# Smaller leading weight transfers and 32-wide block products in an eight-core encoder layer

**Trace summary.** The page is one execution under the profiler, slowest core; times in us unless marked ns, Lnnn a source line. Parts: engine busy times, 40 slices in busy tenths (PEclk is TensorE's granted clock), DMA queues, the critical chain, the costliest instruction groups (busy, mean ns, idle before and its releaser), DMA issues.

```text
span 481.5 us, 7779 instructions; the slowest of 8 cores (476.7 to 481.5 us)
## 1 busy us (share of the span) xinstructions
PE 468.3 (97%) x3287; PEld 432.6 (90%) x3287; DVE 188.2 (39%) x300; ACT 181.5 (38%) x336; POOL 67.8 (14%) x98
## 2 busy tenths in 40 slices
PE   5999999999999999999999999999999999999995
PEld 5998888698988999978887989998999999999994
DVE  0885110085867975374575463115301111000001
ACT  2984111275686857543433345333411111001011
POOL 0002100021112221300121221220311111100000
PEclk9799999999999999999999999999999999999998
DMA  7944231013212202161001349999998888888001
GB/s 170 309 165 131 108 133 44 5 57 95 69 44 88 52 36 89 49 215 44 18 27 45 96 133 263 311 339 299 335 325 272 269 272 272 260 275 277 35 1 49
DMA packets 21523, 73.20 MB, mean 152 GB/s; under 512 B 2528, under 2 KB 3872, under 8 KB 21488
## 3 DMA queue, kind: packets, MB, share of 16 engines
q1 hardware_dynamic: 19504, 65.98, 42.7%
q0 software_dynamic: 1984, 6.72, 4.6%
HBM read 69.90 MB, written 2.75 MB: 151 GB/s over the span
## 4 chain that ended last, share of the span: by engine, by line
PE 92%; DVE 3%; DMA 2%; ACT 2%; issue 1%; SPq 0%; DVEq 0%; ACTq 0%
PE PS L699 37%; PE PS L686 7%; PE PS L687 7%; PE PS L688 7%; PE PS L736 6%; PE PS L737 6%; PE PS L738 6%; DMA sbuf_xs<-xT 2%; PE PS L876 2%; PE PS L843 2%; PE PS L731 2%; PE PS L861 2%; PE PS L930 1%; PE PS L942 1%; PE PS L1066 1%; ACT sbuf_lf L1134 1%
## 5 line engine op out<-in xcount | busy, mean ns | idle before, releaser
L699 PE MATMUL PS<-sbuf_hc,sbuf_raw 128*128 128x144 f32 x572 | 71.0, 286 | 0.1
L699 PEld LDWEIGHTS PS<-sbuf_hc,sbuf_raw 128*128 128x128 f32 x572 | 70.5, 190 | 0.3 <-ACT sbuf_hc L1134 0.3
L686 PE MATMUL PS<-sbuf_H,sbuf_w_hi 128*128 128x352 f32 (+1 forms) x192 | 64.4, 336 | 4.5 <-DVE sbuf_H L1413 4.5
L699 PE MATMUL PS<-sbuf_u,sbuf_raw 128*128 128x144 f32 x512 | 63.0, 286 | 0.0
L699 PEld LDWEIGHTS PS<-sbuf_u,sbuf_raw 128*128 128x128 f32 x512 | 62.9, 190 | 0.0
L687 PE MATMUL PS<-sbuf_H,sbuf_w_hi 128*128 128x352 f32 (+1 forms) x192 | 62.8, 327 | 0.0
L688 PE MATMUL PS<-sbuf_H,sbuf_w_lo 128*128 128x352 f32 (+1 forms) x192 | 62.6, 326 | 0.0
L686 PEld LDWEIGHTS PS<-sbuf_H,sbuf_w_hi 128*128 128x128 f32 x192 | 37.0, 193 | 8.2 <-issue 7.0
L688 PEld LDWEIGHTS PS<-sbuf_H,sbuf_w_lo 128*128 128x128 f32 x192 | 37.1, 193 | 0.0
L687 PEld LDWEIGHTS PS<-sbuf_H,sbuf_w_hi 128*128 128x128 f32 x192 | 37.1, 193 | 0.0
L1134 ACT ACTIVATE sbuf_sqc<-sbuf_h_own 128x144 f32<-128x144 f32 x24 | 7.7, 323 | 73.3 <-DVE sbuf_h_own L1648 58.5
(11 more groups left out here) (263 smaller groups left out, 818.2 us busy)
## 6 DMA issues: line engine op xcount, KB each, us to landing
sbuf_raw<-w SPq DMA_DIRECT2D x114, 512.0 KB, 5.6
sbuf_xs<-xT SPq DMA_DIRECT2D x8, 520.0 KB, 11.2
sbuf_xm<-memT POOLq DMA_DIRECT2D x1, 1024.0 KB, 8.9
sbuf_raw<-w SPq DMA_DIRECT2D x2, 320.0 KB, 9.5
sbuf_h_own<-xT POOLq DMA_DIRECT2D x1, 576.0 KB, 5.5
sbuf_sk<-sk POOLq DMA_DIRECT2D x1, 512.0 KB, 6.1
sbuf_sv<-sv POOLq DMA_DIRECT2D x1, 512.0 KB, 6.6
sbuf_otok<-lvl POOLq DMA_DIRECT2D x1, 512.0 KB, 7.2
```

What stands on the lines that cost most here:

```text
L686: pe.matmul(out, w[0], x[0], start=first, stop=False)
L699: last = pe.matmul(out, raw[raw_of(u)][:, b * P:(b + 1) * P], x[:, first + n, :], start=first + n == 0, stop=first + n == (of or len(block ...
```

**Old kernel.**

| what | value |
|---|---|
| three timed runs | 482.51 us median, 481.39 to 499.26 |
| profiled execution | 483.34 us, span of the slowest core 481.5 us |
| spans of the eight cores | 476.7 to 481.5 us |
| TensorE (PE) busy | 468.3 us, 97% |
| VectorE, ScalarE, GpSimd busy | 188.2, 181.5, 67.8 us |
| mean granted TensorE clock, slowest core | 0.990 |
| transfers from 6 to 12 us | 282 GB/s |
| TensorE idle before its first real product | 4.53 us |
| TensorE idle between 275 and 300 us | 1.18 us, ended by VectorE (DVE) at 280.89 us |

**Task.**

```python
# projection of the normed input, stick-breaking attention and an HGRN2 recurrence side by side
proj = rmsnorm(x, norm_mix) @ w_in
# HGRN2, inside a chunk: keys s act on queries t >= s with a decay; a state comes in from before
o_inter = jnp.einsum('blhk,bhkv->blhv', qc * jnp.exp(cum), s)
scores  = jnp.einsum('bthk,bshk,btshk->bths', qc, kc, decay)
o_intra = jnp.einsum('bths,bshv->bthv', scores, vc)
s_new   = jnp.exp(last)[..., None] * s + jnp.einsum('bshk,bshv->bhkv', kc * jnp.exp(last[:, None] - cum), vc)
# output projection, 4-head cross-attention into 256 memory tokens, squared-ReLU MLP, final norm
p  = jax.nn.softmax(qm @ mem_k * 128 ** -0.5)
om = jnp.einsum('bhqm,bmhd->bqhd', p, mem_v)
```

**Modification.** The leading weights come as one transfer of 128 columns of both K units, then the first input block, then one of 256 columns, then the second block. The squares of the input blocks 1 and 2 are added on GpSimd in place of VectorE. Level products are made only for the blocks in which a pair can fall. The sample's products put 32 frames' worth of columns on the weight side, write four heads to four groups of 32 partitions, and are transposed afterwards. The state product of the sample moves behind the cross-attention values. The last stores are of 1, 3 and 4 blocks in place of 2, 3 and 3, and four warm products fewer are made.

```diff
-LAST_ROWS = (slice(0, 2), slice(2, 5), slice(5, 8))
+LAST_ROWS = (slice(0, 1), slice(1, 4), slice(4, 8))
-    steps += [("warm",), ("k_first", 0), ("k_first", 1)]
-    for kb in range(2):
-        steps += [("xsplit", kb), ("second", kb)]
+    steps += [("warm",), ("k_lead", 0), ("xsplit", 0), ("second", 0), ("k_lead", 1), ("xsplit", 1), ("second", 1)]
...
+K_LEADS = (slice(0, P), slice(P, K_FIRST))
...
-            for i, u in enumerate(FIRST_TWO):
-                sp.dma_start(raw[raw_of(u)][:, 0:K_FIRST], a["w"][u][:, 0:K_FIRST]).then_inc(S[f"kf_in{i}"], 16)
             for kb in range(KB):
+                if kb < len(K_LEADS):
+                    c = K_LEADS[kb]
+                    sp.dma_start(raw_a[:, 0:2, c], a["w"][0:2, :, c].rearrange("u p c -> p u c")).then_inc(S[f"kf_in{kb}"], 16)
                 sp.dma_start(xs[:, kb, :], a["xT"][kb]).then_inc(x_in[kb], 16)
...
-                for _ in range(24):
+                for _ in range(20):
...
@@ GpSimd @@
+            def xsq(kb):
+                if kb in (1, 2):
+                    pool.wait_ge(S["x_sq"], kb + 1)
...
+                    pool.tensor_tensor(SQ[:, 0, :], SQ[:, 0, :], sqx(kb), ALU.add).then_inc(S["x_early"], 1)
...
@@ level, TensorE @@
                 for h in range(HEADS):
-                    cols = slice(h * OWN, (h + 1) * OWN)
-                    last = pe.matmul(PS[:, 2 + n % 2, cols], k[:, cols], q[:, cols], start=True, stop=True)
-                if n == 0 or LEVELS[n - 1] < NQ:
-                    last = pe.matmul(PS[0:HEADS * NQ, 4 + n % 2, 0:HEADS * NQ], k[:, OWP:OW], q[:, OWP:OW],
-                                     start=True, stop=True)
+                    if m == 64:
+                        keys, at = slice(h * OWN, h * OWN + m), slice(h * OWN + m, (h + 1) * OWN)
+                        last = pe.matmul(PS[0:m, 2 + n % 2, at], k[:, keys], q[:, at], start=True, stop=True)
+                        continue
+                    for b in range(0, 4, 2 if m == 32 else 1):
+                        t = h * OWN + 32 * b
+                        at = t + 32 if m == 32 else t
+                        last = pe.matmul(PS[32 * b:32 * b + 32, 2 + n % 2, at:at + 32], k[:, t:t + 32], q[:, at:at + 32],
+                                         start=True, stop=True)
+                if n == 0 or m < NQ:
+                    for b in range(HEADS * NQ // 32):
+                        at = slice(32 * b, 32 * b + 32)
+                        t = slice(OWP + 32 * b, OWP + 32 * b + 32)
+                        last = pe.matmul(PS[at, 4 + n % 2, at], k[:, t], q[:, t], start=True, stop=True)
...
@@ hg_out, TensorE @@
-                hg_out_sample(0)
+                for h in range(HEADS):
+                    at = sample_window(h)
+                    pe.matmul(PS[32 * h:32 * h + 32, 6, 0:P], AS[0:HEADS * NQ, at:at + 32], IM[0:HEADS * NQ, h, :],
+                              start=True, stop=False)
+                for h in range(HEADS):
+                    at = OWP + sample_window(h)
+                    last = pe.matmul(PS[32 * h:32 * h + 32, 6, 0:P], QO[:, at:at + 32], S0[:, h, :],
+                                     start=False, stop=True)
+                last.then_inc(S["hg_o"], 1)
             def hg_out_rest():
-                hg_out_sample(2).then_inc(S["hg_o"], 1)
+                pe.wait_ge(S["hg_oc"], 1)
+                pe.transpose(PS[:, 6, P:2 * P], DD[:, 0:P], ident).then_inc(S["hg_o"], 1)
...
-                pe.matmul(PS[:, 1, :], KdS, IM[0:HEADS * NQ, :, :].rearrange("p h c -> p (h c)"),
+            def hg_end_sample():
+                pe.matmul(PS[:, 0, :], KdS, IM[0:HEADS * NQ, :, :].rearrange("p h c -> p (h c)"),
                           start=True, stop=True).then_inc(S["hg_kd2"], 1)
...
@@ cross_values, TensorE @@
+                if b == 2:
                     for t in range(2):
+                        for h in range(HEADS):
+                            last = pe.matmul(PS[32 * h:32 * h + 32, 2, 0:P], cpT[:, HEADS, t * P + 32 * h:t * P + 32 * h + 32],
+                                             cmv[:, t, h * P:(h + 1) * P], start=t == 0, stop=t == 1)
...
             cross_values(1)
+            pe.wait_ge(S["cr_o"], 2)
+            pe.transpose(PS[:, 6, 0:P], cp[:, 0, 0:P], ident).then_inc(S["cr_av"], 1)
+            hg_end_sample()
...
-                    pe.wait_ge(S["cr_o"], 2)
-                    pe.wait_ge(S["hg_send"], 2)
+                    pe.wait_ge(S["cr_o"], 4)
```

More of the change, by code:

```diff
@@ L313, in build @@
         w_lo = [sb(f"w_lo{i}", [UW], F32R) for i in range(SLOTS)]
-        raw = [sb(f"raw{i}", [UW]) for i in range(RAWS_A)]
+        raw_a = sb("raw_a", [RAWS_A, UW])
+        raw = [raw_a[:, i, :] for i in range(RAWS_A)]
         S0 = sb("S0", [HEADS, P])
@@ L370, in sqx @@
         def sqx(kb):
-            return SQ[:, 1 + (kb - 1) % 3 if kb else 0, :]
+            return SQ[:, (0, 1, 2, 3, 1, 2, 1, 2)[kb], :]
         t_q = overlay("at_q", PAIRS * (O + 32), [("Q", [PAIRS, O], F32), ("QB", [PAIRS, 32], F32)],
@@ L397, in build @@
         names = ("landed_small landed_gains landed_mem landed_lvl lvl_made landed_state landed_sk cut_hi cut_lo proj_done proj_out "
-                 "normed m_sq m_acc m_sum m_ln m_r m_hi m_lo m_rt m_rtok mk_stored mv_stored "
-                 "x_sq x_acc x_sum x_ln x_r x_rt x_rtok x_hi x_lo x_own x_ho tile_lo tile_sum packed k_done k0_raw k01_out warm kf_hi kf_lo kf_in0 kf_in1 "
+                 "normed m_sq m_acc m_sum root_ln m_r m_hi m_lo m_rt m_rtok mem_stored "
+                 "x_sq x_early x_acc x_sum x_ln x_r x_rt x_rtok x_hi x_lo x_own x_ho tile_lo tile_sum packed k_done k0_raw k01_out warm kf_hi kf_lo kf_in0 kf_in1 "
                  "sb_z sb_abs sb_exp sb_ln sb_arg sb_a sb_tr sb_aT sb_av sb_qb sb_o sb_osq sb_ssum sb_rln sb_or sb_on "
@@ L403, in build @@
                  "hg_ge hg_gs hg_im hg_gz mx_sb mx_rdy "
-                 "wo_done wo_x c_sq c_acc c_sum c_ln c_r c_h "
+                 "wo_done wo_x c_sq c_acc c_sum c_r c_h "
                  "mq_done mq_out cr_pad cr_in cr_z cr_nb cr_e cr_p cr_tr cr_pT cr_av cr_o "
@@ L521, in features_of, with sample_window, sample_rows @@
             return (KeyT[:, i] if what == "K" else zf[i % 2])[:, slice(*FEATS[part])]
+        def sample_window(h):
+            return min(h, HEADS - 2) * NQ
+        def sample_rows(h):
+            return 32 * h + h * NQ - sample_window(h)
         GZ, GE = zf[1], t_k["GE"]
@@ L564, in warm @@
                 pool.memset(S0[:], 0.0).then_inc(S["warm"], 1)
+            def xsq(kb):
+                if kb in (1, 2):
+                    pool.wait_ge(S["x_sq"], kb + 1)
+                    if kb == 2:
+                        pool.wait_ge(S["x_early"], 1)
+                    pool.tensor_tensor(SQ[:, 0, :], SQ[:, 0, :], sqx(kb), ALU.add).then_inc(S["x_early"], 1)
             def xnorm():
@@ L651, in store_mem @@
                 pool.wait_ge(*normed(("MK", HEADS - 1, 0)))
-                pool.dma_start(o["mkT"].rearrange("h p c -> p h c"), mkT[:]).then_inc(S["mk_stored"], 16)
+                pool.dma_start(o["mkT"].rearrange("h p c -> p h c"), mkT[:]).then_inc(S["mem_stored"], 16)
                 pool.wait_ge(*evacuated(("MV", 1, 1)))
-                pool.dma_start(o["mv"].rearrange("(t p) c -> p t c", p=P), mv[:]).then_inc(S["mv_stored"], 16)
-            handlers = {"warm": warm, "xnorm": xnorm, "pack": pack, "group": group, "store_v": store_v, "store_k": store_k,
+                pool.dma_start(o["mv"].rearrange("(t p) c -> p t c", p=P), mv[:]).then_inc(S["mem_stored"], 16)
+            handlers = {"warm": warm, "xsq": xsq, "xnorm": xnorm, "pack": pack, "group": group, "store_v": store_v, "store_k": store_k,
                         "sb_norm": sb_norm, "mem_in": mem_in, "memsplit": memsplit, "sample_values": sample_values, "hg_mix": hg_mix, "store_mem": store_mem}
@@ L677, in _ @@
             squares(2)
-            for what, n in (("v_stored", 32), ("k_stored", 16), ("s_stored", 32), ("mk_stored", 16), ("mv_stored", 16)):
+            for what, n in (("v_stored", 32), ("k_stored", 16), ("s_stored", 32), ("mem_stored", 32)):
                 pool.wait_ge(S[what], n)
@@ L773, in warm @@
                 pe.wait_ge(S["warm"], 1)
-                for _ in range(24):
+                for _ in range(20):
                     pe.matmul(PS[:, 7, 0:P], S0[:, 0, :], S0[:, 1, :], start=True, stop=True)
             def xsplit(kb):
-                if kb == 0:
-                    pe.wait_ge(S["kf_lo"], 1)
+                if kb < len(K_LEADS):
+                    pe.wait_ge(S["kf_lo"], 2 * kb + 1)
                 elif kb == K_FIRST // P:
@@ L791, in second @@
             def second(kb):
-                if kb == 0:
-                    pe.wait_ge(S["kf_lo"], 2)
+                if kb < len(K_LEADS):
+                    pe.wait_ge(S["kf_lo"], 2 * kb + 2)
                 elif kb == K_FIRST // P:
@@ L805, in xnorm @@
                 pe.wait_ge(S["landed_small"], 16)
```

(104 more changed lines are left out.)

**Effect.** Faster: a run takes 1.2% less time than it did.

The changed kernel takes 476.41 us (median) against 482.0 us for the kernel before, timed beside it: 0.988 of before, 95% interval 0.9858 to 0.9903, so 4.7 to 6.8 us less. Each median is over six executions, of which two took longer (499 and 505 us before, 531 and 543 us after, there with a granted clock of 0.83 to 0.90 on some cores) and are left out of the ratio. The profiled execution took 475.2 us; the spans of its eight cores lie between 472.6 and 473.4 us, where before they lay between 476.7 and 481.5 us. In the mean of the cores that is 5.8 us less.

The account below looks back on a forecast made before the run. The prediction took TensorE, busy for 468.3 of 481.5 us, to bound the kernel. Its terms for start, levels, HGRN samples and cross-attention summed to -5.7 us; with 0.8 given back it forecast 477.6 us, range 475.0 to 481.2.

Parts of the forecast that it names:

- Levels: Mid-kernel level products: a level falls from 1.24 to 1.0 us; six levels -1.2, the 64 and 32 levels -0.5 each, -2.2 us.
- HGRN sample products: HGRN sample: eight products of 2.6 us become sixteen overlapping passes of 0.6 us and a transpose of 0.25, -1.7 us.
- Cross-attention: Cross-attention sample values: 1.86 us becomes 0.6 us and a transpose of 0.25, -1.0 us.
- the extra round through ScalarE: Cross-attention sample: this added round was claimed to hide behind the moved 512-column product; no time given.
- Start: First real product: 131 KB of weights in place of 393 KB go ahead of the first input block, -0.8 us.
- Last stores: End of the kernel: splitting the last stores differently moves nothing that ends last, so no gain or loss.
- Wait near 280 us: TensorE's wait for DVE (VectorE) near 280 us: faster levels may lengthen it, so 0.8 us was given back.
- The slower way: Levels and samples: a 32-wide pass costs the same 58 ns as a 64-wide one, a level 2.1 us, the kernel 486 us.

**Why the prediction came out near the time, and which of its steps missed.**

The main cause of the 5.8 us (0.988 of 482 us; the forecast was 477.6, the measured time 476.4) is that the level products, 32 columns wide and written to four groups of 32 output partitions, run beside each other on TensorE. With the full level products put back alone, on a second chip, the kernel was at 0.9973 of before, and the stretch that holds the levels, up to the state products, went from 224.7 back to 228.9 us, exactly the value before the change.

- **Levels, forecast -2.2 us, measured -4.2: the mis-sized term.** The prediction halved the 58 ns of a 64-wide pass to 29 ns for a 32-wide one and put a level of 36 passes at 1.0 us. It took 0.46 us in place of 1.24. Five of the eight levels had been that long, not six; the other three took 0.81 us. The prediction had already read, from eight 32-wide passes that kept TensorE busy for 0.6 us though each lasted 391 ns, that such passes overlap; it used that for the sample products and not for the levels. With all of them put in one output group 32 passes took 1.04 us, 32 ns each, near the 29 ns; in four groups 0.27 us. So the pass was sized about right, and the factor of four was left out. Each level's own time fell by 0.4 to 0.8 us, but the switch to narrow products delays them by 0.1 us each (2.05 us instead of 1.96 from the sixteen passes ahead of a level to its first), so the stretch gained 4.2.
- The Trainium skill says the same in "TensorE: Matmul & The Clock Gate", section "Part 3: Packing small matmuls — row/col tiling": outputs that start at different 32-partition strips land in different column groups and run concurrently. The measured 3.9 times for four groups agrees.
- **HGRN sample products, forecast -1.7 us, measured -1.8.** Sixteen passes, written to four groups of output partitions, took 0.71 us in place of 2.6; held.
- **Cross-attention, forecast -1.0 us, measured +0.2: this step failed.** The sample values did shrink, from 1.7 to 0.57 us. The prediction said that the extra round through ScalarE hides behind the sample's 512-column state product, moved to stand behind the values, and TensorE shows no wait there; but it did not ask what that product had been hiding where it stood. There TensorE now waits 0.92 us for VectorE's weights, and the transpose adds 0.2 us. With the product put back to its old place that wait vanished and the stretch from the scores to the output products shortened from 11.8 to 11.3 us.
- **Start, forecast -0.8 us, measured -0.4 in the mean of the cores, none of it shown to come from the new order: this step missed too.** The first real product did start earlier, 9.6 us in the mean of the cores instead of 11.3. But the time was handed back at the next blocks: TensorE waits two to six times where it waited one to three times, and the sum of squares, which needs all eight blocks, starts at 37.9 us instead of 38.3 in the mean. With the old start put back it starts at 37.85 us, and the kernel was at 0.988 of before on the second chip, as the whole change was on the first. The prediction counted the bytes ahead of the first block and left out what the other blocks wait for. That differs by core. On one, ScalarE prepared blocks almost without a gap from 13.4 to 24.3 us, and VectorE's splits behind it (the low parts of the blocks), slowed beside GpSimd's additions, ran to 27.3 us; on another an input block landed only at 22.9 us.
- **TensorE's clock in the start was not in the forecast.** Before, four cores ran 3.4 us (one of them 6.8 us) at a granted clock of 0.5, after waits of 2.6 to 4.5 us for the first product. In the changed kernel it was three cores, after waits of 2.2 to 2.6 us, for 3.4 us. The core with 6.8 us was the slowest before; its sum of squares started at 40.9 us, while the latest of any core was 38.6 us in the changed kernel and 38.5 us with the old start put back. The 2.3 us between the slowest cores of the two profiles are thus no gain of the new transfers.
- **Last stores, forecast nothing, measured +0.4 us.** The prediction said that their new split moves nothing that ends last. The store that ends last grew from three blocks to four, and from the last product to the end it is 5.9 us in place of 5.5 in the mean of the cores. No kernel with the old split alone was run.
- **Wait near 280 us, +0.8 us given back: did not grow.** It is 1.2 us in both traces; VectorE's work ahead of it moved forward with the levels.
- **The slower way, a 32-wide pass as dear as a 64-wide one**, did not happen; even in one group it is 32 ns. That kernel, without the overlap, is the nearest to it: 1.004 of before, in one run on the second chip.
- **The sum was near by luck.** The levels gave 2.0 us more than forecast and the wait did not take its 0.8; start, cross-attention and last stores gave 2.0 us less between them.

**What to carry to other kernels.**

Cutting a matmul into small blocks pays only when neighbouring blocks go to different groups of 32 output partitions: 32 passes took 0.27 us in four groups and 1.04 us in one, and in one group the level cost as much as the full product, most of which a mask throws away. Before a product is moved behind something, look at what it covers in its old place: a busy engine can hide a wait that appears once the product has gone. An earlier first instruction is worth only what the following inputs let it keep; measure at the first point where all inputs have been used, and on all cores, since one slow start sets the time of the slowest. The last store should be a small one: nothing runs beside it.

**What the runs showed of the hardware.**

- Passes with 32 weight columns and 32 moving columns started 8.4 ns apart on average (32 in 0.27 us) over four output groups, and 32 ns apart in one; each lasts 0.2 us.
- Two GpSimd additions of 1,040 columns took 3.0 us each, where VectorE takes 1.2 us, and VectorE's splits that ran beside them took up to 3.5 us instead of 1.3. The Trainium skill, "SBUF — State Buffer", section "🔬 SBUF: two separate sides", describes a port pair that the two engines share and that one holds for a whole instruction while the other is blocked; the stretched splits agree with that.
- In the start, where the granted clock was 0.5, passes of 352 columns started 0.29 us apart, and 0.16 us where it was 1.00.
- A store of 288 KB at the very end took 2.8 us from issue to landing (median of one core's), one of 216 KB 2.4 us.
- The same kernel took 482 us on one chip and 507.66 us on another. The runs on the second show a mean granted clock of 1.00 up to 340 us and 0.80 to 0.83 after it, with TensorE busy throughout. In the four kernels profiled there it fell 5.9 to 8.8 us after the first product with the cross-attention's output weights, at 338 to 340 us in the shortest and at 346 to 347 us in the longest, so with the same step and not at a fixed time; what sets this was not tried.
